# Hybrid decoder layer: the last semaphore wait of an operation carried by the instruction itself

## What was changed

`op` collects the waits that the operation needs. All but the last are recorded as separate instructions as before; the last is attached to the operation's own instruction with `_wait_ge`. Transfers (`dma`) and barriers record their waits as before. Nothing else differs.

```diff
-    def _wait(self, eng, key, val):
+    def _wait(self, eng, key, val, collect=None):
...
-            eng.prog.append(lambda h, sem=sem, val=val, src=src: h.wait_ge(sem, self.rank[src][val]))
+            res = (sem, lambda val=val, src=src: self.rank[src][val])
         else:
-            eng.prog.append(lambda h, sem=sem, val=val: h.wait_ge(sem, val))
+            res = (sem, lambda val=val: val)
+        if collect is not None:
+            collect.append(res)
+        else:
+            eng.prog.append(lambda h, res=res: h.wait_ge(res[0], res[1]()))
...
-        self._deps(eng, reads, writes)
+        pend = []
+        self._deps(eng, reads, writes, pend)
+        for res in pend[:-1]:
+            eng.prog.append(lambda h, res=res: h.wait_ge(res[0], res[1]()))
+        last = pend[-1] if pend else None
         eng.count += 1
-        eng.prog.append(lambda h, fn=fn, sem=eng.sem, idx=eng.count, w=self.waited[engname]:
-                        (fn(h).then_inc(sem, 1) if idx in w else fn(h)))
+
+        def run(h, fn=fn, sem=eng.sem, idx=eng.count, w=self.waited[engname], last=last):
+            ins = fn(h)
+            if last is not None:
+                ins._wait_ge(last[0], last[1]())
+            if idx in w:
+                ins.then_inc(sem, 1)
+            return ins
+        eng.prog.append(run)
```

More of the change, by code:

```diff
@@ L77, in _wait, with _deps @@
             self.waited[src].add(val)
-            eng.prog.append(lambda h, sem=sem, val=val, src=src: h.wait_ge(sem, self.rank[src][val]))
+            res = (sem, lambda val=val, src=src: self.rank[src][val])
         else:
-            eng.prog.append(lambda h, sem=sem, val=val: h.wait_ge(sem, val))
+            res = (sem, lambda val=val: val)
[3 more added lines that the diff above has]
+            eng.prog.append(lambda h, res=res: h.wait_ge(res[0], res[1]()))
         eng.known[key] = val
-    def _deps(self, eng, reads, writes):
+    def _deps(self, eng, reads, writes, collect=None):
         best = {}
@@ L102, in _deps @@
         for k, v in best.items():
-            self._wait(eng, k, v)
+            self._wait(eng, k, v, collect)
     def _mark(self, key, val, reads, writes):
```

## The computation

```python
def hybrid_layer(x, ...):                      # x: (8, 2048, 1024) float32
    h = rmsnorm(x, norm_in_w)
    qkv, z_g, b_g, a_g, gate_b, gate_c, h_c, z_c = split(h @ w_in)
    qkv = silu(causal_depthwise_conv(qkv, conv_qkv_w))
    q, k = l2norm(q) * 128 ** -0.5, l2norm(k)  # 8 heads x 128
    beta = sigmoid(b_g)
    g = -exp(A_log) * softplus(a_g + dt_bias)
    o = gated_delta_rule_chunked(q, k, v, g, beta)   # triangular solve and recurrent state
    o = rmsnorm(o, gdn_norm_w) * silu(z_g)
    y_c = gate_b * (causal_depthwise_conv(gate_c * h_c, conv_w) + conv_b) * silu(z_c)
    return x + concat([o, y_c]) @ w_out

def reference(x, ...):
    return rmsnorm(hybrid_layer(x, ...), final_norm_w)
```

## Baseline

| | before |
|---|---|
| time, median of 3 | 1781.67 us (1774.81 to 1841.24) |
| profiled execution | 1777.22 us, span 1775.6 us on its slowest core |
| TensorE busy | 1534.1 us, 86% |
| ScalarE busy | 842.7 us, 47% |
| VectorE busy | 678.3 us, 38% |
| GpSimd busy | 404.6 us, 23% |
| mean granted TensorE clock, slowest core | 0.858 |

### One profiled run, no edit

How to read it: one execution, slowest core, us unless ns; L and a number is a source line. 1 busy time by engine, 2 the same in 40 slices (tenths; PEclk the granted TensorE clock), 3 DMA queues, 4 the chain that set the end, 5 groups by cost and what they waited for, 6 DMA issues and landing times.

```text
span 1775.6 us, 29822 instructions; the slowest of 8 cores (1759.6 to 1775.6 us)
## 1 busy us (share of the span) xinstructions
PE 1534.1 (86%) x8804; PEld 1103.5 (62%) x8804; DVE 678.3 (38%) x1701; ACT 842.7 (47%) x1916; POOL 404.6 (23%) x739
## 2 busy tenths in 40 slices
PE   1458888888888888888888888888888989999998
PEld 1336777776767767677777677676777744444443
DVE  3413333333333343433443333433333334434343
ACT  4345555555555555555555555555555322222222
POOL 0122222222222222222222222222221024343100
PEclk9988888888888888888888888888886589999999
DMA  6500100010001001000100010010000173221243
GB/s 177 92 1 1 25 1 1 1 25 1 1 1 25 1 1 25 1 1 1 25 1 1 1 25 1 1 25 1 1 1 1 25 142 49 34 39 25 72 143 130
DMA packets 29469, 49.93 MB, mean 28 GB/s; under 512 B 3072, under 2 KB 20864, under 8 KB 29312
## 3 DMA queue, kind: packets, MB, share of 16 engines
q0 software_dynamic: 19936, 21.07, 8.0%
q1 hardware_dynamic: 9376, 26.95, 4.8%
HBM read 60.69 MB, written 8.39 MB: 39 GB/s over the span
## 4 chain that ended last, share of the span: by engine, by line
PE 75%; ACT 12%; issue 6%; DVE 4%; POOL 1%; DMA 1%; SPq 0%; ACTq 0%; DVEq 0%; POOLq 0%
PE p_pb L517 12%; PE p_pb L550 12%; PE p_pb L559 7%; PE p_pb L984 6%; PE p_pb L596 6%; PE p_pb L727 5%; PE p_pb L710 5%; PE p_pb L714 4%; PE p_pb L681 2%; ACT s_kqT L579 2%; ACT s_acc L589 2%; PE p_pb L571 2%; PE p_pb L650 2%; PE p_pb L654 1%; ACT s_xp L555 1%
## 5 line engine op out<-in xcount | busy, mean ns | idle before, releaser
L731 DVE TENSOR_TENSOR s_TTm<-p_pb,s_TTm 128x256 fp32r<-128x256 f32 x384 | 162.8, 424 | 329.9 <-PE p_pb L727 328.7
L718 ACT CAST s_PPall<-p_pb 128x512 fp32r<-128x512 f32 x320 | 189.1, 591 | 182.1 <-PE p_pb L714 182.0
L550 PE MATMUL p_pb<-s_hT,s_wbuf 128*128 128x512 bf16 x768 | 256.9, 464 | 0.0
L517 PE MATMUL p_pb<-s_hT,s_wbuf 128*128 128x512 bf16 x1024 | 223.2, 381 | 1.4 <-ACT s_mixT L837 1.0
L517 PEld LDWEIGHTS p_pb<-s_hT,s_wbuf 128*128 128x128 bf16 x1024 | 100.5, 98 | 123.9 <-issue 4.6
L727 PE MATMUL p_pb<-s_TTm,s_PPall 128*128 128x128 f32 x768 | 161.3, 293 | 5.4 <-ACT s_PPall L721 0.6
L710 PE MATMUL p_pb<-s_PPall 128*128 128x128 f32 x640 | 158.6, 284 | 0.0
L727 PEld LDWEIGHTS p_pb<-s_TTm,s_PPall 128*128 128x128 f32 x768 | 134.7, 198 | 31.9 <-issue 14.7
L546 POOL TENSOR_SCALAR s_dg<-s_ident,s_cqw 128x128 fp32r<-128x128 f32 x384 | 142.6, 371 | 48.5 <-POOL s_dg L546 48.3
L559 PE MATMUL p_pb<-s_xp,s_dg 128*128 128x512 f32 x384 | 144.2, 479 | 11.0 <-ACT s_xp L555 6.9
L714 PE MATMUL p_pb<-s_PPall 128*128 128x128 f32 x512 | 132.9, 284 | 0.0
(11 more groups left out here) (150 smaller groups left out, 2683.9 us busy)
## 6 DMA issues: line engine op xcount, KB each, us to landing
s_wbuf<-wsg POOLq DMA_DIRECT2D x16, 1024.0 KB, 9.8
s_xt<-x SPq DMA_DIRECT2D x16, 512.0 KB, 4.7
s_xr<-x SPq DMA_DIRECT2D x16, 512.0 KB, 4.4
y<-s_yt SPq DMA_DIRECT2D x16, 512.0 KB, 2.9
s_wo<-wout POOLq DMA_DIRECT2D x4, 1024.0 KB, 23.4
s_nwb<-nw SPq DMA_DIRECT2D x1, 512.0 KB, 10.5
s_fnwb<-fnw SPq DMA_DIRECT2D x1, 512.0 KB, 5.1
s_ident<-ident SPq DMA_DIRECT2D x5, 64.0 KB, 3.3
```

Of the source, the lines that this page charges most:

```text
L517: fw.op("pe", lambda h, c=c, pi=pi: h.matmul(PB[pi][:, :], lhsT=wbuf[i_w][:, c, col0:col0 + 128], rhs=hT[:, c, tb * 512:(tb + 1) * 512], s ...
L550: fw.op("pe", lambda h, c=c, pa=pa, s=s: h.matmul(PB[pa][:, :], lhsT=wbuf[iw][:, c, s * 128:(s + 1) * 128], rhs=hT[:, c, bsl], start=(c == ...
L718: fw.op("act", lambda h, q=q: h.copy(out=PPall[:, q, :, :, :].rearrange("p a t n -> p (a t n)"), in_=PB[3 + q][:, :]), reads=[bank[3 + q]] ...
L731: fw.op("dve", lambda h, q=q, tsl2=tsl2: h.tensor_tensor(out=tsl2, in0=PB[5 + q][:, 0:256], in1=tsl2.bitcast(F32), op=ALU.add), reads=[ban ...
```

## On the chip

Run time went down by 4.7%.

| | before | after |
|---|---|---|
| time, median | 1779.07 us (10 runs) | 1694.21 us (10 runs) |
| ratio | | 0.9528 (95% interval 0.9502 to 0.9555) |
| span of the slowest core in the profiled execution | 1775.6 us | 1689.1 us |
| instructions in the trace | 29822 | 24513 |
| TensorE / ScalarE / VectorE / GpSimd busy | 1534.1 / 842.7 / 678.3 / 404.6 us | 1496.9 / 845.6 / 676.4 / 404.7 us |

The change takes 4.7% off, about 85 us. The number of operations on each engine is the same; what is gone from the trace are 5,309 separate waits.

What follows compares the result with a forecast made beforehand. The main stage was taken as bound by TensorE and, between its streams, hand-overs to ScalarE and VectorE. About 1,040 hand-overs at 0.025 us give 26 us, from some 1,778 to 1,752; predicted 1,753 us, range 1,718 to 1,782.

Steps and rivals of the forecast that it cites:

- TensorE's streams with hand-overs to ScalarE and VectorE between them: Main stage: bound by TensorE and, between its streams, hand-overs; TensorE 75% of the chain, ScalarE 12%, VectorE 4%, issue 6%.
- the last stages: Last stage: TensorE busy 177 of 186 us, so nothing to win; in the middle busy 706 of 800 us, with gaps.
- The clock: TensorE: faster hand-overs may also shorten spells at the lower clock; no size given, the reason for the range's long lower side.
- The sum: Whole kernel: about 1,040 hand-overs at 0.025 us give 26 us, from some 1,778 us to 1,752.
- The price of a separate wait: At hand-overs on the chain: 0.02 to 0.04 us of the 0.14 us between a VectorE addition and TensorE's next product.
- the gap of 0.17 us before a dependent GpSimd scaling: Before each dependent GpSimd scaling: upper bound of the separate wait's cost, 0.17 us, 48.3 us over 288 of them.
- The number of hand-overs: On the chain: 73 of 107 us issue are about 520 hand-overs to TensorE, as many lead from it; about 1,040.
- The rival, weight loads held back by the carried wait: At 384 product pairs: half of 0.198 us exposed adds 38 us, giving 1,816 us; slower by over 2% had chance 0.05.

## Review

### Why the prediction was right in its direction and wrong in its size

The change took 85 us off, from 1779 to 1694 us, where 1,753 us was forecast with 1,718 as the lower bound. The main cause is the separate wait at the hand-overs on the chain that ended last. A wait of its own, once met, took 0.07 us more until the ScalarE or VectorE operation behind it began, and 0.10 us more until TensorE's product began, than a wait carried by the operation: 0.09 against 0.02 us, 0.14 against 0.04 us. With the last wait put back as a separate instruction on all engines but TensorE the kernel took 1749.5 us, which left 26 of the 85 us. With as many separate waits put back as before, but on counts met long before, it took 1710.3 us: the hand-overs stayed at 0.02 and 0.04 us and only 16 us were lost. So it is mostly not the number of instructions that was paid for, it is the step from the met wait to the operation.

The Trainium skill's page "Perfetto Trace Analysis", section "Per-engine timelines", gives the order of events that fits: an instruction of VectorE or ScalarE is decoded and pushed into a hardware wait queue, where it waits for its semaphores, while an instruction that the sequencer handles alone waits there before the next is decoded. The traces agree: the sequencer's piece of 0.02 us and the issue behind it (0.04 us) vanish from the chain when the wait is carried.

About half of the gain came by way of TensorE's clock. In the blocks TensorE was idle for 38.2 us less and ran the same 6641 products in 41.1 us less, at a granted clock of 0.83 instead of 0.81 (1.00 is 2.4 GHz, 0.50 is 1.2 GHz).

Point by point:

- That TensorE's streams with hand-overs to ScalarE and VectorE between them bound the blocks, and that the last stages would win nothing: right. The blocks gave 79.3 of the 86.5 us by which the spans differ; the products of the convolution groups took 223.2 and 222.2 us.
- The clock: this step failed, and by the most. The sum put it at nothing; a shorter spell at the lower clock was named only as a reason for the low side of the range, without a price. It measured 41.1 us of the 79.3 in the blocks. The 38.2 us less idle time alone would have given about 1,740 us, inside the range; with the clock the time left it.
- The price of a separate wait, 0.025 us at a hand-over: this step failed too. It was guessed as a small part of a gap of 0.14 us, and it is 0.07 to 0.10 us. VectorE's dependent small operations show the same price: they started 0.27 us apart and now start 0.20 us apart. Of the gap of 0.17 us before a dependent GpSimd scaling, named as a bound, about 0.075 us was the wait (48.5 us in all became 26.8, over 288 gaps).
- The number of hand-overs, about 1,040, half of them to TensorE: wrong the other way. Counted piece by piece, the chain that ended last before the change has some 450 changes of engine, some 160 of them to TensorE. The forecast put two thirds of the chain's 107 us of "issue" time (the engine waits for nothing that the profile shows) down to hand-overs; the gaps at changes of engine are 52 us, and 47 us lie between operations of ScalarE alone, table loads among them. After the change the gaps at changes of engine are 17 us, so 35 us are gone. That the sum's 26 us came near this is luck: a price three to four times too small on more than twice the number.
- One block compared before and after (40.74 and 37.56 us) shows where the clock came in: 1.53 of its 3.18 us were won in a stretch in which TensorE never paused, which went from 11.77 us at a granted clock of 0.61 to 10.24 us at 0.71.
- The rival, weight loads held back by the carried wait: it did not come about. The 768 loads in question took 198 ns before and after, and idle time before them fell from 31.9 to 23.6 us.

What ends the spell at the lower clock earlier is only in part settled. It is not mainly the shorter stall in the recurrence: with separate waits there alone the kernel took 1708.6 us at a clock of 0.85, as with the change, and TensorE's busy time, which the change had brought from 1528 to 1491 us over the whole trace (median of the cores), was 1499 us. With waits carried there alone the kernel took 1765.0 us, and TensorE was busy for 1520 us. So most of the clock's share hangs on hand-overs outside the recurrence; on which, no run shows. With TensorE's idle time filled by extra products the granted clock was 0.91 without and with the change and the change still brought about 102 us, though over another chain. The halves of 38 and 41 us are read from the two traces; no run had the one without the other along the original chain.

### What to carry to other kernels

In a kernel of short dependent operations that change engines at every step, count the hand-overs on the chain that ended last and price the wait by the trace: here 0.07 to 0.10 us for each that stood alone. Carrying it won 4.7% of the kernel's time, about half of that by way of the clock. Attach the wait that is met last to the operation, which need not be the last one in the list: here one hand-over from ScalarE to VectorE in most blocks kept 0.09 us for that reason. Waits met earlier may stand alone at little cost (16 us for 5,309 of them). When a chain of hand-overs gets shorter, read the granted clock by stretch as well, since the time at the lower clock moved with it.

### What the runs showed of the hardware that was not expected

A table load of ScalarE no longer waits for the data of the operation that it serves. Before the change, the load for the logarithm of the output norm stood behind the wait; the bracket gives the idle time before it and what ended it.

```profile
864.01 1.28 ACT L821 ACT_TABLE_LOAD   x1 [0.35 <-DVE s_hso L819]
```

After the change it begins before VectorE has even written that data (811.32 + 0.17 us).

```profile
811.30 1.28 ACT L836 ACT_TABLE_LOAD   x1
811.32 0.17 DVE L834 TENSOR_SCALAR s_hso<-s_hso 128x4 f32<-128x4 f32 x1 [0.53 <-ACT s_junk L826]
```

That is 0.35 us of ScalarE's time in a block; it lay off the chain in the kernels compared, where TensorE streams at that point, and on it once TensorE's idle time was filled.
